# One unread product ahead of dense tiles, in a hybrid encoder step

### Which function is being tuned?

```python
def token_mix(xn, past, w_in, b_f, w_branch, w_gate, w_out):
    (a_q, a_k, a_v, i_q, i_k, i_w, b_q, b_k, b_v, c_q, c_k, c_v, c_f) = jnp.split(xn @ w_in, points, axis=-1)
    ...
    o = jnp.stack([o_a, o_b, o_c], axis=2).reshape(B, T, N_BRANCH, BRANCH_W)
    branch = jnp.einsum('btnw,nwd->btnd', o, w_branch)
    gate = jax.nn.sigmoid((xn @ w_gate).reshape(B, T, N_BRANCH, D_MODEL))
    return jnp.einsum('btnd,btnd->btd', gate, branch) @ w_out, new_rows

def trunk(...):
    for l in range(DEPTH):
        m, rows = token_mix(rmsnorm(x, norm_mix[l]), ...)
        x = x + m
        f, conv_state = conv_ffn(rmsnorm(x, norm_ffn[l]), ...)
        x = x + f
    return rmsnorm(x, norm_final), new_state
```

### Which lines change?

`narrow` issues one product of `columns` columns with the first weight block of the tile that follows and the first columns of the tile's high operand. It writes to columns 800 and up of the bank pair that the tile is about to use, which the tile doesn't touch, and nothing reads them. It stands behind the tile's wait for `dfree`. The number of columns is 128 + 16 l + 2 j for layer l and tile j.

```diff
-            def project(l, u, d, wait=no_wait):
+            def narrow(before, d, c, columns, src):
+
+                pe.wait_ge(low_done, before + c + 1)
+                pe.matmul(dbank[d % 2][:, 512 + HALF:512 + HALF + columns], wh[:, c % SPLIT_SLOTS, 0:P],
+                          src[:, 0, 0:columns], start=True, stop=True, skip_group_check=True)
+
+            def project(l, u, d, wait=no_wait, columns=0):
                 pe.wait_ge(dfree[d % 2], freed(l, d))
+                if columns:
+                    narrow(l * CHUNKS, d, 2 * u, columns, xh)
                 dense(l * CHUNKS, wait, 2 * u, dhalf[d % 2], xh, xl, range(KD))
...
                         if m == C:
                             for j in range(4):
-                                project(l, U_Q[C] + j, D_Q[C] + j)
+                                project(l, U_Q[C] + j, D_Q[C] + j, columns=P + 16 * l + 2 * j)
...
                     for j in range(2, KD):
                         d = D_BR[m] + j
                         pe.wait_ge(dfree[d % 2], freed(l, d))
+                        narrow(l * CHUNKS, d, 2 * U_BR[m] + j, P + 16 * l + 2 * j, oh)
                         dense(l * CHUNKS, no_wait, 2 * U_BR[m] + j, dhalf[d % 2], oh, ol, range(4))
 
                 for j in range(KD):
-                    project(l, U_OUT + j, D_OUT + j, xn_wait(l, 1) if j == 0 else no_wait)
+                    project(l, U_OUT + j, D_OUT + j, xn_wait(l, 1) if j == 0 else no_wait, P + 16 * l + 2 * j if j else 0)
```

### What did one profiled run look like?

How to read it: one execution, slowest core, us unless ns; L and a number is a source line. 1 busy time by engine, 2 the same in 40 slices (tenths; PEclk the granted TensorE clock), 3 DMA queues, 4 the chain that set the end, 5 groups by cost and what they waited for, 6 DMA issues and landing times.

```text
span 2104.0 us, 39764 instructions
## 1 busy us (share of the span) xinstructions
PE 2086.9 (99%) x15926; PEld 1983.6 (94%) x15934; DVE 1395.2 (66%) x2612; ACT 1006.0 (48%) x1635; POOL 228.9 (11%) x162
## 2 busy tenths in 40 slices
PE   8999999999999999999999999999999999999998
PEld 8898988898999999999998989889989999999998
DVE  7669637878747763676465895488787377637753
ACT  6267325647626652444352672255475266424432
POOL 0022000000041110011310220000001301001112
PEclk9999999999999999999999999999999999999999
DMA  6231222121122222222232212221211222222222
GB/s 203 77 106 41 91 81 96 51 81 51 61 81 81 80 90 91 90 80 90 91 108 81 93 44 93 78 96 51 81 51 61 81 89 81 90 91 80 90 85 93
DMA packets 53764, 175.05 MB, mean 83 GB/s; under 512 B 6720, under 2 KB 11408, under 8 KB 53632
## 3 DMA queue, kind: packets, MB, share of 16 engines
q1 hardware_dynamic: 47168, 158.88, 24.0%
q0 software_dynamic: 2688, 9.95, 1.2%
q10 hardware_dynamic: 3776, 4.34, 0.6%
HBM read 160.25 MB, written 12.90 MB: 82 GB/s over the span
## 4 chain that ended last, share of the span: by engine, by line
PE 99%; ACT 0%; DVE 0%; DMA 0%; issue 0%; DVEq 0%; SPq 0%; ACTq 0%
PE d L1499 63%; PE d L1547 15%; PE ab L1593 4%; PE d L1881 2%; PE d L1558 2%; PE d L1890 2%; PE ab L1820 1%; PE ab L1832 1%; PE d L1736 1%; PE d L1597 1%; PE ab L1869 1%; PE ab L1499 1%; PE ab L1814 0%; PE ab L1645 0%; PE ab L1676 0%; PE d L1693 0%
## 5 line engine op out<-in xcount | busy, mean ns | idle before, releaser
L481 ACT ACTIVATE wh<-raw 128x512 fp32r<-128x512 f32 x548 | 345.7, 632 | 717.5 <-PE d L1499 563.9
L853 DVE TENSOR_TENSOR wl<-raw,wh 128x512 fp32r<-128x512 f32 x548 | 388.5, 710 | 303.4 <-ACT wh L481 294.7
L1499 PE MATMUL d<-xh,wh 128*128 128x288 f32 x2400 | 513.8, 295 | 6.9 <-DVE wl L851 6.9
L1499 PE MATMUL d<-xl,wh 128*128 128x288 f32 x2400 | 511.3, 294 | 0.0
L1499 PE MATMUL d<-xh,wl 128*128 128x288 f32 x2400 | 511.0, 293 | 0.0
L1499 PEld LDWEIGHTS d<-xh,wh 128*128 128x128 f32 x2400 | 383.1, 188 | 11.3 <-issue 10.2
L1499 PEld LDWEIGHTS d<-xl,wh 128*128 128x128 f32 x2400 | 383.0, 188 | 0.0
L1499 PEld LDWEIGHTS d<-xh,wl 128*128 128x128 f32 x2400 | 383.0, 188 | 0.0
L1547 PE MATMUL d<-xh,wh 128*128 128x288 f32 x768 | 173.6, 307 | 0.0
L1547 PE MATMUL d<-xh,wl 128*128 128x288 f32 x768 | 164.6, 295 | 0.0
L1547 PE MATMUL d<-xl,wh 128*128 128x288 f32 x768 | 164.3, 295 | 0.0
(11 more groups left out here) (321 smaller groups left out, 3300.7 us busy)
## 6 DMA issues: line engine op xcount, KB each, us to landing
raw<-in_w SPq DMA_DIRECT2D x286, 512.0 KB, 3.5
out_o_k<-k POOLq DMA_DIRECT2D x4, 1152.0 KB, 7.2
out_o_v<-v POOLq DMA_DIRECT2D x4, 1024.0 KB, 8.9
x<-in_xT SPq DMA_DIRECT2D x8, 288.0 KB, 5.8
k<-in_bc_k_past ACTq DMA_DIRECT2D x4, 512.0 KB, 4.2
v<-in_bc_v_past ACTq DMA_DIRECT2D x4, 512.0 KB, 5.2
out_y<-z SPq DMA_DIRECT2D x4, 432.0 KB, 2.7
raw<-in_w SPq DMA_DIRECT2D x4, 256.0 KB, 6.1
```

The source lines that it names most:

```text
L481: act.activation(wh[:, c % SPLIT_SLOTS, :], stored, ACT.Copy).then_inc(high_done, 1)
L853: dve.tensor_tensor(lows, stored, highs, ALU.subtract).then_inc(low_done, 1)
L1499: ins = pe.matmul(outs[half], w_, r_[:, kk, HALF * half:HALF * half + HALF], start=first and n == 0 and begin, stop=last and n == len(kks) ...
```

### What were the times without the change?

| | before |
|---|---|
| time, median of 3 | 2106.25 us |
| span of the profiled execution | 2104.0 us |
| TensorE products (PE) busy | 2086.9 us, 99% |
| TensorE weight loads (PEld) busy | 1983.6 us, 94% |
| VectorE busy | 1395.2 us, 66% |
| ScalarE busy | 1006.0 us, 48% |
| GpSimd busy | 228.9 us, 11% |
| share of PE in the chain that ended last | 99% |
| mean granted TensorE clock | 0.999 of full speed |
| longest idle time of PE, waiting for the first weights | 6.9 us |

### Did it help?

The kernel now needs 0.55% more time.

The changed kernel takes 2117.7 us (2117.17 to 2118.08, 4 runs) against 2106.32 us before: a ratio of 1.0055, with a 95% interval of 1.0042 to 1.0068. It is slower by 11.4 us, or 0.20 us for each of the 58 extra products. The profiled execution of the changed kernel spans 2116.0 us, 12.0 us more than before.

What follows compares the result with a forecast made beforehand. The prediction took TensorE to bound the kernel. A price of 4.4 us against a return of 6.4 us made a gain of 2 us: 2104.3 us, with a range of 2099 to 2112 us.

Steps and rivals of the forecast that it cites:

- Where the bound is: Where the change acts: TensorE carries 99% of the chain of waits and hardly idles; 58 extra products go straight into its queue.
- The price: 58 extra products, 29 in each layer, at 0.075 us each for a mean of 143 columns: 4.4 us; at 0.11, 6.4 us.
- Two pitches that an extra product can turn: Mixer A's branch through output projection: 0.2667 us a pair, against 0.2600 behind the norm's sum, until a different product breaks it.
- How much of it returns: About two thirds of 9.5 us, so 6.4 us, since a different product doesn't always leave the fast pitch.
- its two terms: 6.4 us from 1920 products at 3.3 ns in the broken stretches; some 3 us more in untouched tiles behind.
- What lies behind the norm's sum: Behind the norm's sum, a product of another kind, 26 pairs run at 0.2600 us; no time change was counted there.
- its worst case: The narrow product leaves the pitch as it is and costs 0.11 us; the kernel ends at 2112.6 us.

### Why was the prediction wrong?

The main cause of the 11.4 us is the last extra product of layer 1, by the pitch (the distance between the starts of equal products) in which it leaves TensorE. It turns the slow pitch (0.2667 us for a pair of 288-column products) to the fast one (0.2600 us) just ahead of the norm's sum, and the norm's sum turns fast to slow. The 3054 products of layer 1's MLP behind it then take 407.40 us in place of 397.23. Without that product alone the kernel took 2108.1 us; with it alone, added to the kernel before, 2115.65 us against 2106.31.

- **Where the bound is: right.** The prediction took TensorE as the whole chain with no idle time. After the change PE is still 99% of the chain, at a mean granted clock of 0.999, and all that was gained or lost was the time of its own products.
- **The price: too low.** The prediction took 0.075 us a product, 4.4 us for 58, from distances of 0.06 to 0.11 us between starts of small products. In the branch tiles the extra product cost 0.10 to 0.11 us, and 0.09 us in the middle of the MLP. At 0.105 us the 58 cost 6.1 us, 1.7 us more than forecast. The first start behind the extra product did come only 0.06 us after it, but the distance to the next pair was 0.31 us and not 0.26: half of the price stood one row further down. By the Trainium skill, TensorE: Matmul & The Clock Gate, section "Back-to-back issue gap", 128-column products in a stream with weight loads keep some 81 ns from start to start, which as an estimate would be 4.7 us for 58; the 0.09 to 0.11 us measured here are above it.
- **Two pitches that an extra product can turn: right.** The prediction read them as a phase that lasts until a different product comes. (Its stretch of 284 pairs ends in the MLP's first tile, not in the output projection; the pitch is the same.) In the changed kernel 33 of the 58 extra products came at the slow pitch, and 28 of them left the fast one. With a single extra product, 75 us ahead of layer 1's norm's sum, all 576 products between them ran fast.
- **How much of it returns: too high.** The prediction counted 6.4 us, two thirds of a full return of 9.5 us (its two terms, 6.4 in the tiles with an extra product and 3 in the tiles behind, add up to 9.4). The 28 fast tiles with an extra product, 18 of 24 products and 10 of 48, gave back 3.0 us at 3.3 ns a product, and the tiles behind gave back 1.4 us, nearly all in layer 1. That is 4.4 us. All 25 extra products that came at the fast pitch left the slow one, so putting one ahead of every tile undid about every second gain.
- **What lies behind the norm's sum: the step that failed.** The prediction saw the fast pitch behind the norm's sum and took this product as one that sets it, whatever comes in; the MLPs, over a third of the time, were left out of the sum. The norm's sum doesn't set the pitch. Four of them stand ahead of dense tiles in each trace. Of these 32 in the eight traces, 17 came in slow and left fast, 14 came in fast and left slow, and one came in slow and left slow. Ahead of the MLPs it was slow to fast in both layers before the change, fast to slow in layer 1 of the changed kernel, and fast to slow twice with one extra product in each layer, which took 2126.28 us. The kernel before already had one that came in fast and left slow, ahead of layer 1's mixers at 1063.47 us; that row spoke against the step. The sum had 0 us for a term of 10.17 us. The range ended at 2112 us, since its worst case also had the MLP unchanged.
- **Net.** 6.1 us of price less 4.4 us of return, 10.2 us in layer 1's MLP and 0.2 us ahead of the first extra product make 12.1 us, against 12.0 us between the two spans. The median times differ by 11.4 us.

### What carries over to other kernels?

Where TensorE is the chain from end to end, read its rate from the starts of equal products, stage by stage, and set it beside the same stage of the other trace: here a difference of 2.5% in a stage of 400 us was 10 us, more than the 6 us that all 58 extra products cost. An edit of one product can change the rate of stages that it doesn't touch, so compare these too before the added work is blamed, and test by removing the last product ahead of the stage that changed. A filler product that helps the tiles behind it has to be judged with the next product of another kind included, and not ahead of each tile, where the second undoes the first.

### What was not expected of the hardware?

- TensorE ran the same stream of 288-column products at two rates, 130.1 and 133.4 ns each, with the granted clock at its full level, 2.4 GHz (a mean of 0.999 in every profiled execution, 1.00 in these stretches), and no wait in either. A rate once taken held through 3216 products, 418.30 or 429.00 us. By the Trainium skill, TensorE: Matmul & The Clock Gate, section "Wait — 56ns, not 53.3ns?", a warm product takes its columns at 2.4 GHz and about 2.5 ns; as an estimate that is 122.5 ns for 288 columns, and both rates measured here are above it.
- Which product turns the rate isn't a matter of its columns alone. 146 and 158 columns made slow tiles fast in the mixers and left them slow in the MLP. The slow pitch has one distance of 140 ns in every four, and where this one falls went with the outcome: in the mixers the pair ahead of the extra product was one without it (0.26 us), ahead of the 158 columns in the MLP one with it (0.27 us; the 146 columns stood right behind the norm's sum, with no dense pair ahead), and the one norm's sum of 18 that came in slow and left slow also stood behind a pair with it, the 17 others behind a pair without. This is read from the traces and not tested. It isn't all: with the same pair ahead, 134 columns left slow tiles slow in layer 0's output projection and 152 columns did so in four places. What the state is inside TensorE (how weight loads and products lie to each other, or reads of the operands) no run here shows; it stays open.
- The extra product's length hardly mattered: 132 columns (568.68 us, the fast tile) and 134 columns cost 0.10 to 0.11 us, and 158 in the MLP 0.09 us.
